# The end of a two-layer encoder kernel in column halves, and four changes of order near its start

### What is the reference?

```python
def rms_norm(x, g):
    x32 = x.astype(jnp.float32)
    y = x32 * lax.rsqrt(jnp.mean(x32 * x32, axis=-1, keepdims=True) + EPS)
    return (y * g.astype(jnp.float32)).astype(x.dtype)
...
    mem_n = rms_norm(mem, mem_norm_g)
    for i in range(DEPTH):
        h = rms_norm(x, mix_norm_g[i])
        x = x + mixer_i(h, positions)
        x = x + memory_cross_attention(rms_norm(x, xa_norm_g[i]), mem_n, xa_wq[i], xa_wkv[i], xa_wo[i])
        h = rms_norm(x, ffn_norm_g[i])
        x = x + (swiglu(h, ...) if i == 0 else moe_swiglu(h, ...))
    return rms_norm(x, final_norm_g)
```

### What does the change do?

The end: the last slab of each pass finishes the left 512 columns of the result ahead of the right ones; after the last pass each half is rounded, spread and added by itself, in four pieces (two token tiles by two halves), with the squares of each piece on ScalarE. VectorE multiplies X by the final gain as soon as X is complete, and behind the root the two token tiles are scaled by VectorE and ScalarE, each with its own store on its own queue.

The start: x is loaded as two transfers, its squares are taken by ScalarE (first tile) and VectorE (second tile); ScalarE's first activation, which loads the table, stands ahead of its gain-row transfers; the rests of x's transposes stand between VectorE's rests of the first and second slab; the products of k stand ahead of the memory tokens' norm and turn.

The expert part: the loads of the first expert's first four slabs stand ahead of the wait and the two loads of gate slabs that are held for a later expert.

```diff
@@ -377,7 +379,8 @@
 
         @block.sync
         def _(sp):
-            sp.dma_start(X[:, :, :], x[0].rearrange("(t p) n -> p t n", p=P)).then_inc(in_x, 16)
+            sp.dma_start(X[:, 0, :], x[0, 0:P, :]).then_inc(in_x, 16)
+            sp.dma_start(X[:, 1, :], x[0, P:2 * P, :]).then_inc(in_x1, 16)
             sp.dma_start(const[:, :], consts[:, 0:3 * P + 56]).then_inc(in_const, 16)
             for name, k in STREAM:
                 if name in ("fgu", "fdn"):
...
@@ -449,9 +452,12 @@
                 blocks_in(q, e, 1, NB, behind)
                 last_in(q, e, behind)
 
+            opening_in(0, 0, False)
             sp.wait_ge(xs_o, 2 * XH)
             gate_in(HP, HP, HB + 1, False)
-            with sp.Fori(0, HP) as q:
+            blocks_in(0, 0, 1, NB, False)
+            last_in(0, 0, False)
+            with sp.Fori(1, HP) as q:
                 expert(q, q, False)
             opening_in(HP, HP, False)
             blocks_in(HP, HP, 1, HB, False)
...
@@ -473,9 +479,8 @@
                 with sp.Fori(NE, n_pass) as q:
                     col = sp.value_load(table[0:1, bass.ds(q + 1, 1)], min_val=NE, max_val=2 * NE - 1)
                     expert(q, col - NE, True)
-            for t in range(2):
-                sp.wait_ge(out_rdy, t + 1)
-                sp.dma_start(out[0, t * P:(t + 1) * P, :], fin_o[:, t, :]).then_inc(out_done, 16)
+            sp.wait_ge(out_rdy, 1)
+            sp.dma_start(out[0, 0:P, :], fin_o[:, 0, :]).then_inc(out_done, 16)
             sp.wait_ge(out_done, 32)
 
 
...
@@ -522,6 +527,8 @@
 
 
             act.dma_start(pos_i[:, :], positions[0].rearrange("(k p) -> k p", p=P)).then_inc(in_pos, 16)
+            act.wait_ge(pool_link, 1)
+            nc.scalar.activation(mx[:, 15:16], half[:, 0:1], ACT.Square).then_inc(act_link, 1)
             for name, v in (("mem", mem_norm_g), ("x0", mix_norm_g[0]), ("x1", mix_norm_g[1]), ("xa0", xa_norm_g[0]),
                             ("xa1", xa_norm_g[1]), ("ffn", ffn_norm_g[0]), ("moe", ffn_norm_g[1]),
                             ("ret", ev_ret_gn_g[0]), ("dif", od_gn_g[0])):
...
@@ -530,11 +537,11 @@
             act.dma_start(rows[ROWS["conv"]:N_ROWS, :],
                           ev_conv_w[0].rearrange("j (k p) -> (j k) p", p=P)).then_inc(in_row, 16)
 
-            def squares(name, src):
+            def squares(name, src, into=rot[:, :, :].rearrange("p a n -> p (a n)")):
 
                 k = 2 * [n for n in NORMS if n != "ret"].index(name)
                 for t in range(2):
-                    nc.scalar.activation(rot[:, :, :].rearrange("p a n -> p (a n)"), src[:, t, :], ACT.Square,
+                    nc.scalar.activation(into, src[:, t, :], ACT.Square,
                                          accum_out=sums[:, t:t + 1]).then_inc(n_sq, 1)
                     act.wait_ge(n_sq, k + t + 1)
 
...
@@ -555,10 +562,9 @@
                         events[i]()
 
 
-            act.wait_ge(pool_link, 1)
-            nc.scalar.activation(mx[:, 15:16], half[:, 0:1], ACT.Square).then_inc(act_link, 1)
             act.wait_ge(in_x, 16)
-            squares("x0", X)
+            nc.scalar.activation(rot[:, :, :].rearrange("p a n -> p (a n)"), X[:, 0, :], ACT.Square,
+                                 accum_out=sums[:, 0:1]).then_inc(n_sq, 1)
             for n in range(AHEAD):
                 cut_hi(act, n)
             act.wait_ge(setup_v, 3)
...
@@ -568,10 +574,10 @@
             nc.scalar.activation(sin[:, :, :], ang[:, :, :], ACT.Sin).then_inc(setup_s, 1)
             nc.scalar.activation(cos[:, :, :], ang[:, :, :], ACT.Sin, scale=0.5).then_inc(setup_s, 1)
             stage("evq", 2)
+            stage("evk", 2)
             act.wait_ge(in_mem, 16)
-            squares("mem", tbt)
+            squares("mem", tbt, u[:, 8192:9216])
             turn_hi("mem", m_hi)
-            stage("evk", 2)
             stage("evv", 2)
             act.wait_ge(in_misc, 8 * 16)
             nc.scalar.activation(decay[:, :, :], decay[:, :, :], ACT.Exp).then_inc(setup_s, 1)
...
@@ -876,14 +882,23 @@
             with act.Fori(HP + 1, n_pass) as q:
                 a_next(q, True)
                 a_pass(q, [(1, NB, True)])
-            y_up(n_pass - 1)
-            n_fin = 2 + 2 * [n for n in NORMS if n != "ret"].index("fin")
-            for t in range(2):
-
-                act.wait_ge(x_half if t == 0 else combined, n_pass + t)
-                nc.scalar.activation(rot[:, :, :].rearrange("p a n -> p (a n)"), X[:, t, :], ACT.Square,
-                                     accum_out=sums[:, t:t + 1]).then_inc(n_sq, 1)
-                act.wait_ge(n_sq, n_fin + t + 1)
+            for o in range(2):
+                if o == 0:
+                    act.wait_ge(y_left, n_pass)
+                else:
+                    act.wait_ge(slab_used, G0 + PASS * n_pass)
+                nc.scalar.activation(y_hi[:, 512 * o:512 * o + 512], ps[:, 2 + o, :], ACT.Copy).then_inc(y_top, 1)
+            spare = (rot[:, 0, :], rot[:, 1, :], e_sig[:, :], e_act[:, :])
+            for i in range(4):
+                act.wait_ge(x_fin, i + 1)
+                t, o = i % 2, i // 2
+                nc.scalar.activation(spare[i], X[:, t, 512 * o:512 * o + 512], ACT.Square,
+                                     accum_out=sums[:, i:i + 1]).then_inc(n_sq, 1)
+            act.wait_ge(n_rstd, NORMS["fin"] + 1)
+            act.wait_ge(xg_rdy, 2)
+            nc.scalar.activation(fin_o[:, 1, :], fin_o[:, 1, :], ACT.Copy, scale=rstd[:, 1:2]).then_inc(out_half, 1)
+            act.wait_ge(out_half, 1)
+            act.dma_start(out[0, P:2 * P, :], fin_o[:, 1, :]).then_inc(out_done, 16)
 
 
         @block.vector
...
@@ -941,11 +956,14 @@
             V.tensor_copy(pos[:, :], ps[:, 7, 0:2]).then_inc(setup_v, 1)
             dve.wait_ge(setup_t, 2)
             V.tensor_copy(cols[:, :], ps[:, 6, 0:N_ROWS]).then_inc(setup_v, 1)
+            dve.wait_ge(in_x1, 16)
+            V.tensor_tensor_reduce(u[:, 9216:10240], X[:, 1, :], X[:, 1, :], 1.0, 0.0, ALU.mult, ALU.add,
+                                   sums[:, 1:2]).then_inc(n_sq, 1)
             norm("x0", X, tat)
-            for n in range(AHEAD):
-                cut_lo(dve, n)
+            cut_lo(dve, 0)
             dve.wait_ge(setup_v, 3)
             turn_lo("x0", a_hi, a_lo)
+            cut_lo(dve, 1)
             dr = ROWS["dif"]
             link(V.tensor_scalar(cols[:, dr:dr + 8], cols[:, dr:dr + 8], 1.0 - LAM0, None, ALU.mult))
 
...
@@ -993,12 +1011,14 @@
                 ins.then_inc(acc_free, 2)
 
             stage("evq", 2)
-            norm("mem", tbt, tbt)
-            turn_lo("mem", m_hi, m_lo)
             dve.wait_ge(slab_used, FIRST["evk"])
             rotate(acc("evq", 0, 2), ev_qr, RH, 32, 0, rotated)
             dve.wait_ge(acc_free, BANKS["evk"])
-            stage("evk", 2, {1: lambda: rotate(acc("evk", 0, 2), ev_kr, RH, 32, 0, rotated)})
+            stage("evk", 2)
+            norm("mem", tbt, tbt)
+            dve.wait_ge(slab_used, FIRST["evk"] + 2)
+            rotate(acc("evk", 0, 2), ev_kr, RH, 32, 0, rotated)
+            turn_lo("mem", m_hi, m_lo)
             stage("evv", 2, {1: lambda: freed(V.tensor_copy(ev_v, acc("evv", 0, 2)), 2)})
             dve.wait_ge(setup_s, 3)
             link(V.tensor_scalar(decay[:, :, :], decay[:, :, :], -1.0, None, ALU.mult))
...
@@ -1521,15 +1541,29 @@
             with dve.Fori(HP + 1, n_pass) as q:
                 v_next(q, True)
                 v_pass(q, [(1, NB, True)], q < n_pass - 1)
-            v_y(n_pass - 1)
-            add_pass(n_pass, column(n_pass - 1))
+            col = column(n_pass - 1)
+            for o in range(2):
+                half_ = slice(512 * o, 512 * o + 512)
+                dve.wait_ge(y_top, n_pass + o)
+                V.tensor_tensor(y_lo[:, half_], ps[:, 2 + o, :], y_hi[:, half_].bitcast(F32),
+                                ALU.subtract).then_inc(y_sb, 1)
+            for i in range(4):
+                t, o = i % 2, i // 2
+                half_ = slice(512 * o, 512 * o + 512)
+                dve.wait_ge(c_ps, 2 * n_pass + i + 1)
+                V.scalar_tensor_tensor(out=X[:, t, half_], in0=ps[:, (6, 2)[t] + o, :],
+                                       scalar=gate16[:, t, bass.ds(col, 1)], in1=X[:, t, half_], op0=ALU.mult,
+                                       op1=ALU.add).then_inc(x_fin, 1)
 
             dve.wait_ge(in_fin, 16)
-            dve.wait_ge(n_sq, 2 + 2 * sum(n != "ret" for n in NORMS))
+            dve.wait_ge(x_fin, 4)
+            for t in range(2):
+                V.tensor_tensor(fin_o[:, t, :], X[:, t, :], fin_g, ALU.mult).then_inc(xg_rdy, 1)
+            dve.wait_ge(n_sq, 4 + 2 * sum(n != "ret" for n in NORMS))
+            link(V.tensor_tensor(sums[:, 0:2], sums[:, 0:2], sums[:, 2:4], ALU.add))
             means("fin", 2, D)
-            for t in range(2):
-                V.scalar_tensor_tensor(out=fin_o[:, t, :], in0=X[:, t, :], scalar=rstd[:, t:t + 1], in1=fin_g,
```

(33 more changed lines are left out.)

### What does the profiler show before the change?

How to read it: one execution, slowest core, us unless ns; L and a number is a source line. 1 busy time by engine, 2 the same in 40 slices (tenths; PEclk the granted TensorE clock), 3 DMA queues, 4 the chain that set the end, 5 groups by cost and what they waited for, 6 DMA issues and landing times.

```text
span 1706.4 us, 23441 instructions
## 1 busy us (share of the span) xinstructions
PE 1662.5 (97%) x8722; PEld 1421.3 (83%) x8722; DVE 1292.8 (76%) x1099; ACT 1044.7 (61%) x943; POOL 21.0 (1%) x32
## 2 busy tenths in 40 slices
PE   5999999999999998999999999999999999999996
PEld 4897899999887787788888888888888888888885
DVE  6773656555467764698888988988988988988986
ACT  5351445444356553577777777777777777777774
POOL 1000000000000100000000000000000000000000
PEclk9996999999999999999999999999999999999998
DMA  9651545655653443699999999999979999999993
GB/s 317 197 174 46 188 131 157 195 176 194 197 174 126 136 159 133 225 362 377 323 366 380 328 378 366 329 371 371 328 282 366 325 377 349 344 372 348 362 366 121
DMA packets 222436, 461.46 MB, mean 270 GB/s; under 512 B 7314, under 2 KB 52580, under 8 KB 222388
## 3 DMA queue, kind: packets, MB, share of 16 engines
q1 hardware_dynamic: 221696, 459.53, 75.6%
q0 software_dynamic: 528, 1.22, 0.2%
q10 hardware_dynamic: 164, 0.04, 0.0%
HBM read 459.72 MB, written 1.05 MB: 270 GB/s over the span
## 4 chain that ended last, share of the span: by engine, by line
issue 60%; PE 35%; DVE 3%; ACT 1%; DMA 1%; POOL 0%; ACTq 0%; DVEq 0%; SPq 0%; POOLq 0%
PE ps L1595 14%; PE ps L1561 6%; PE ps L1581 6%; PE ps L1785 4%; PE ps L1671 1%; PE ps L1717 1%; PE ps L1697 1%; DVE w_lo L372 1%; PE ps L1661 1%; ACT w_hi L368 1%; DMA raw<-in_moe_w_gate 1%; PE ps L1811 0%; DMA rows<-in_ev_conv_w 0%; DVE a_lo L917 0%; DVE u L1073 0%
## 5 line engine op out<-in xcount | busy, mean ns | idle before, releaser
L372 DVE TENSOR_TENSOR w_lo<-raw,w_hi 128x2048 fp32r<-128x2048 f32 x431 | 981.3, 2290 | 239.5 <-ACT w_hi L368 238.7
L368 ACT ACTIVATE w_hi<-raw 128x2048 fp32r<-128x2048 f32 x431 | 825.8, 1919 | 341.8 <-PE ps L2007 123.4
L2007 PE MATMUL ps<-w_hi,e_hi 128*128 128x512 f32 x896 | 354.9, 396 | 2.4 <-DVE w_lo L372 1.3
L2007 PE MATMUL ps<-w_hi,e_lo 128*128 128x512 f32 x896 | 349.6, 390 | 0.0
L2007 PE MATMUL ps<-w_lo,e_hi 128*128 128x512 f32 x896 | 349.0, 390 | 0.0
L2007 PEld LDWEIGHTS ps<-w_hi,e_hi 128*128 128x128 f32 x896 | 168.3, 188 | 37.5 <-DVE w_lo L372 3.2
L2007 PEld LDWEIGHTS ps<-w_hi,e_lo 128*128 128x128 f32 x896 | 168.1, 188 | 36.0
L2007 PEld LDWEIGHTS ps<-w_lo,e_hi 128*128 128x128 f32 x896 | 168.4, 188 | 33.3
L2029 PE MATMUL ps<-w_hi,at_hi 128*128 128x512 f32 x448 | 175.1, 391 | 1.9 <-DVE at_lo L1444 1.9
L2029 PE MATMUL ps<-w_hi,at_lo 128*128 128x512 f32 x448 | 174.4, 389 | 0.0
L2029 PE MATMUL ps<-w_lo,at_hi 128*128 128x512 f32 x448 | 174.3, 389 | 0.0
(11 more groups left out here) (299 smaller groups left out, 1871.2 us busy)
## 6 DMA issues: line engine op xcount, KB each, us to landing
raw<-in_moe_w_up SPq DMA_DIRECT2D x112, 1024.0 KB, 7.2
raw<-in_moe_w_gate SPq DMA_DIRECT2D x110, 1024.0 KB, 7.2
raw<-in_moe_w_down SPq DMA_DIRECT2D x110, 1024.0 KB, 6.6
raw<-in_xa_wkv SPq DMA_DIRECT2D x16, 1024.0 KB, 5.2
raw<-in_ev_w_in SPq DMA_DIRECT2D x14, 1024.0 KB, 8.6
raw<-in_od_w_in SPq DMA_DIRECT2D x12, 1024.0 KB, 5.1
raw<-in_ffd_w_gate SPq DMA_DIRECT2D x11, 1024.0 KB, 5.3
raw<-in_ffd_w_up SPq DMA_DIRECT2D x11, 1024.0 KB, 5.4
```

The costliest lines, as they stand in the source:

```text
L368: nc.scalar.activation(w_hi[:, n % CUT, :], at_, ACT.Copy).then_inc(hi_cut, 1)
L372: nc.vector.tensor_tensor(w_lo[:, n % CUT, :], place(n, r, behind)[0], w_hi[:, n % CUT, :].bitcast(F32), ALU.subtract).then_inc(lo_cut, 1)
L2007: mm = T.matmul(ps[:, bank, :], s, m, start=(h == 0 and k == 0 and j == 0), stop=(h == 1 and k == 3 and j == 2))
```

### How fast was the old version?

| what | value |
|---|---|
| time, median of 3 (lowest to highest) | 1707.51 us (1706.68 to 1708.7) |
| profiled execution: its own time, and its span | 1708.24 us, 1706.4 us |
| TensorE busy (matmuls, weight loads) | 1662.5 us (97%), 1421.3 us (83%) |
| VectorE busy | 1292.8 us (76%) |
| ScalarE busy | 1044.7 us (61%) |
| GpSimd busy | 21.0 us (1%) |
| mean granted TensorE clock, share of full speed | 0.987 |
| DMA | 461.46 MB, mean 270 GB/s |

### Faster or slower?

Run time went down by 0.58%.

| | kernel before | changed kernel |
|---|---|---|
| time, median of 5 (lowest to highest) | 1707.51 us (1706.46 to 1708.7) | 1697.06 us (1696.43 to 1699.78) |
| ratio, 95% interval | | 0.9942 [0.9928, 0.9955] |
| profiled execution: its own time, its span | 1708.24, 1706.4 us | 1698.08, 1696.3 us |
| TensorE busy | 1662.5 us (97%) | 1660.8 us (98%) |
| VectorE busy, ScalarE busy | 1292.8, 1044.7 us | 1294.8, 1045.0 us |

The account below looks back on a forecast made before the run. The prediction took TensorE, 97% busy, to bound nearly the whole span, so that only its uncovered ends and gaps could pay. It summed 1707.5 - 2.1 (tail) - 0.4 (start) = 1705.0 us, range 1702.3 to 1707.8.

Parts of the forecast that it names:

- The term put at nothing: Ahead of the experts: the expert loads aren't waited for, so the fix of their order was given nothing.
- The end: After the last expert product: work in halves has the data ready 8.7 us behind it, 2.5 sooner; gain 2.1 us.
- the term for the stores: At the span's end: both stores start together instead of 1.24 us apart, which gives back about 0.4.
- The start: From the kernel's opening through k, v and the memory norm: net gain 0.4 us.
- the memory turn's gap: At the start: the 3.09 us gap moves from in front of k to in front of v, mostly returning; gain 1.
- the moved rests: At the first product: moving x's rests ahead of one slab rest saves 2.24 us, half of 4.48.
- VectorE's squares: At the start: VectorE's squares, 1.2 us, now follow the gain rows' landing, counted against the gain.
- the early table load: At the start: the table load delays the gain-row transfers by up to 1.5 us, counted against the gain.
- The two parts that the prediction did count: The tail, gain 2.1 us, and the start, net gain 0.4 us.

### Why was the prediction wrong?

**The main cause.** The changed kernel took 1697.06 us instead of 1707.51, and about 7 of the 10.4 us come from the order of the loads ahead of the experts. With that order alone changed the kernel took 1700.43 us, 7.1 less. With everything else changed and that order kept it took 1705.39 us. In the kernel before, two slabs of 1 MB that a later expert needs were loaded ahead of the first expert's gate slab, behind a wait for the attention heads. The gate slab was issued at 667.54 us, and its cut could begin 9.3 us later. ScalarE waited 9.97 us to cut it, VectorE 11.19 us for the cut, and the residual add stood behind that in VectorE's order, so TensorE waited 5.14 us for X. It then ran part of the next stretch at the lower clock (0.75 mean granted from 680 to 684 us and 0.83 from 684 to 688). All four kernels with this wait show such a fall, and the three without it ran at full clock from 680 to 684 us. From the last head's rounding to the first rest of the gathered tokens 37.18 us passed before and 30.33 now: 5.14 of the 6.85 us are the wait, and about 1.7 the lower clock (an estimate from those shares).

**The step that failed** is "The expert loads aren't waited for; I give that order fix nothing." The prediction names no row for it: its rows cover the first 62 and the last 17 us. In the expert passes TensorE indeed hardly waits for a slab, and it uses the first expert's gate slab only more than 20 us after its landing. But ScalarE waited for that slab, and each engine follows one fixed order of work, so the wait held the residual add and with it TensorE. The wait list of the whole span had the cost in plain sight: TensorE's wait for X, 5.1 us, was its second longest. The term put at nothing measured about 7 us.

**What held the load.** The two slabs for the later expert, and not the wait for the heads alone: with the first expert's loads put ahead of those two but still behind the wait, the kernel took 1700.27 us, and the slab's cut began 5.2 us behind the wait instead of 10.6. X was then ready 0.1 us ahead of TensorE's turn of it. The Trainium skill's page "DMA: Bandwidth & Descriptors" (section "Queues, rings and completion order") says that within a queue each DMA engine consumes its descriptors in ring order. This case's traces agree: with 2 MB ahead the slab could be cut 5.3 us later, while DMA moved about 390 GB/s, at which 2 MB take about 5.4 us (an estimate from that rate).

**The end: right in its steps up to the stores, too large in sum.** The forecast was data for the last store ready 8.7 us behind the last product, 2.5 us sooner. Measured: 8.71 us (1683.53 to 1692.24), against 11.24. What failed is the term for the stores: starting both together was to give back 0.4 us, and it gave back 0.85 (from the last data to the end of the span 3.16 us before, 4.01 after). The two stores together move 1.05 MB at about 400 GB/s, some 2.6 us, back to back in both kernels. So the end follows the first store's data, which were ready at 1702.05 before and 1691.84 after: 4.36 and 4.41 us ahead of the end, and in all seven profiles between 4.3 and 4.4. From the last product's rounding to the end of the span 12.7 us pass now and 14.2 to 14.5 passed with the old end: 1.5 to 1.8 us instead of the forecast's 2.1.

**The start: one term had the wrong sign, and the sum was too small.** The forecast was 0.4 us: 1 from the memory turn's gap and 2.24 from the moved rests, less 1.2 for VectorE's squares and up to 1.5 for the early table load, which was to delay the gain rows. Three of these came out near or somewhat under: the gap fell from 3.09 to 1.91 us, the squares took 1.22 us on VectorE behind the gain rows, and from the first turn of x to the first product 3.30 us pass instead of 4.79, 1.5 us from the rests. The table load delayed nothing: it ran from 1.31 to 2.59 us, the first gain-row transfer was issued at 1.38 us (1.31 before), and the rows were on TensorE at 9.60 instead of 10.31 us. So the first product began at 17.37 instead of 18.30 us, 0.9 sooner where the terms had it 0.5 later. From the first instruction to the copy of v 54.78 us pass with the new start and 56.28 with the old (means of three profiles each, without a fall of the clock), 1.5 us. With the start alone changed the kernel took 1707.06 us, whose interval (0.9988 to 1.0007) can hold that 1.5 but does not show it. The three parts make 1.5 + 6.85 + 1.6 = 10.0 us, which would have put the time at 1697.5.

**The two parts that the prediction did count came near their sum, in part by luck**: start and end without the new order of loads took 2.4 us off (0.9977 to 0.9995), where 2.5 were forecast, but the end was forecast about 0.5 too large and the start about 1.1 too small. The size of the whole result was missed by the one term set to zero.

**What stays open.** With everything but the order of loads changed the kernel lay 8.3 us above the changed kernel, and the stretch ahead of the experts accounts for 7.4. The fall of the clock at 1676 us in the changed kernel's profile gives back 1.5 us. It follows a wait of 1.9 us that six other profiles share without that loss in the expert stage, so it was taken for chance; nothing was tried that would settle it. Nor was it tried whether the smaller memory gap makes the fall at 32 us rarer: one of four profiles with the old gap has it, none of three with the new.

### What carries over to other kernels?

Before a change of order is priced at zero, ask of each engine in the chain what stands behind the wait in its own program order, and list the waits of the whole span, not of the stages that look important: a slab that TensorE doesn't need for another 20 us held it for 5, by way of two engines in order. Prefetches for a far stage belong behind the loads of the next one on a shared queue, and where two final stores fill the DMA engines back to back, as here at about 400 GB/s, the end goes by when the first can start. A stage seen in one pair of profiles may differ by the clock alone; set it beside profiles of other kernels that share the stage.

### What did the runs show of the hardware?

ScalarE's table load (1.28 us) does not hold its DMA queue: transfers were issued 0.07 us after the load began. (The Trainium skill's page "ScalarE: Activation LUTs", section "What ACT_TABLE_LOAD costs", measures about 1283 ns for the load; the trace agrees with 1.28.) TensorE's clock fell behind the 5 us wait in all four profiles that had it (of the kernel before, with the new start alone, with the new end alone, and with everything but the order of the loads changed; 0.50 to 0.75 mean granted from 680 to 684 us), and in none of the three without it (1.00), so the wait cost about 1.7 us more than itself: 6.85 for 5.1.
